# RWKV pass: K and V of a chunk turned token-major two steps later than A and B

**Profiler page.** How to read it: one execution, slowest core, us unless ns; L and a number is a source line. 1 busy time by engine, 2 the same in 40 slices (tenths; PEclk the granted TensorE clock), 3 DMA queues, 4 the chain that set the end, 5 groups by cost and what they waited for, 6 DMA issues and landing times.

```text
span 3023.9 us, 85757 instructions; the slowest of 8 cores (2995.9 to 3023.9 us)
## 1 busy us (share of the span) xinstructions
PE 2182.3 (72%) x35553; PEld 1318.0 (44%) x35684; DVE 1703.6 (56%) x2826; ACT 1720.2 (57%) x3460; POOL 728.6 (24%) x1180
## 2 busy tenths in 40 slices
PE   2567776776767777766666676646887477999997
PEld 1355445554545555554444444423333133333343
DVE  2566556654666556565666655633333185757574
ACT  3677767776767667666656655455444252535231
POOL 0322213321222113121221111032443530212121
PEclk9778878788778777877787777768999699878899
DMA  5000001000110110000000001051322880111101
GB/s 147 29 30 3 30 30 31 17 16 30 31 30 3 30 30 10 17 16 16 16 16 16 16 2 36 17 152 33 74 60 44 144 133 28 47 42 43 41 28 42
DMA packets 57018, 119.34 MB, mean 39 GB/s; under 512 B 7008, under 2 KB 30560, under 8 KB 56640
## 3 DMA queue, kind: packets, MB, share of 16 engines
q1 hardware_dynamic: 26112, 93.96, 9.4%
q0 software_dynamic: 30528, 19.90, 5.2%
HBM read 116.42 MB, written 17.30 MB: 44 GB/s over the span
## 4 chain that ended last, share of the span: by engine, by line
PE 40%; DVE 23%; ACT 21%; issue 11%; DMA 2%; POOL 2%; POOLq 1%; SPq 0%; DVEq 0%; ACTq 0%
PE pb L510 11%; PE pcq L543 6%; PE pcq L1636 4%; ACT utok L727 2%; DVE TT L948 2%; PE pcq L1248 2%; PE pcq L1628 2%; DVE NL L937 2%; PE pb L1636 2%; PE pb L1257 2%; PE pb L1208 2%; DVE At L921 2%; DVE t L923 2%; PE pbf L561 1%; ACT NL L800 1%
## 5 line engine op out<-in xcount | busy, mean ns | idle before, releaser
L510 PE MATMUL pb<-uT,w_in_bf 128*128 128x256 bf16 (+2 forms) x1815 | 350.4, 353 | 58.3 <-ACT lwbuf L738 38.1
L747 ACT ACTIVATE tmp<-pb,pc 128x256 f32<-128x256 f32 (+2 forms) x234 | 131.8, 567 | 256.9 <-PE pb L510 256.5
L510 PEld LDWEIGHTS pb<-uT,w_in_bf 128*128 128x128 bf16 x1872 | 189.2, 108 | 203.3 <-issue 107.2
L948 DVE TENSOR_TENSOR TT<-pcq,TT 128x512 bf16<-128x512 f32 x325 | 209.7, 683 | 89.9 <-PE pcq L543 88.9
L543 PE MATMUL pcq<-NL 64*64 64x64 bf16 x9360 | 221.4, 205 | 45.1 <-DVE S L976 22.7
L1628 PE MATMUL pcq<-u2T,wu 128*128 128x512 bf16 x914 | 236.5, 414 | 18.0 <-DVE hal L1731 13.9
L1043 POOL COPY carry<-tmp 128x1 f32<-128x1 f32 x234 | 43.4, 186 | 849.9 <-ACT tmp L747 849.3
L543 PEld LDWEIGHTS pcq<-NL 64*64 64x64 bf16 x9360 | 196.6, 120 | 108.8 <-issue 102.7
L543 PE MATMUL pcq<-TT,NL 64*64 64x64 bf16 x5200 | 150.2, 205 | 82.0 <-ACT NL L800 42.1
L800 ACT ACTIVATE NL<-pcq 128x512 bf16<-128x512 f32 x325 | 190.3, 598 | 8.4 <-PE pcq L543 7.5
L543 PEld LDWEIGHTS pcq<-TT,NL 64*64 64x64 bf16 x5200 | 126.7, 120 | 117.0 <-issue 104.5
(11 more groups left out here) (247 smaller groups left out, 5350.1 us busy)
## 6 DMA issues: line engine op xcount, KB each, us to landing
xb<-xl SPq DMA_DIRECT2D x65, 512.0 KB, 3.8
hb<-hmid SPq DMA_DIRECT2D x33, 512.0 KB, 3.6
wu<-w_up POOLq DMA_DIRECT2D x176, 64.0 KB, 3.2
xbc<-xl SPq DMA_DIRECT2D x18, 512.0 KB, 6.6
hmid<-xrc SPq DMA_DIRECT2D x17, 512.0 KB, 3.2
out<-hb SPq DMA_DIRECT2D x16, 512.0 KB, 2.7
w_dn_bf<-w_down POOLq DMA_DIRECT2D x22, 256.0 KB, 20.7
kbuf<-w_in SPq DMA_DIRECT2D x4, 896.0 KB, 5.8
```

What stands on the lines that cost most here:

```text
L510: ins = e.matmul(b[:, 0:W], w_in[:, dk, cc * 128:(cc + 1) * 128], uT[:, dk, 0:W], start=(dk == 0), stop=(dk == 7))
L747: ins = e.activation(out=tmp[z % 2][:, 1:W + 1], in_=ringP["pj", t, cc][:, 0:W], func=AF.Copy, scale=pc[:, MU + cc:MU + cc + 1])
L948: ins = e.tensor_tensor(out=TT[x][n][:, :, :], in0=two(ringC["T", ch, lev]), in1=TT[x][o][:, :, :], op=ALU.add)
```

**Starting point.**

| what | value |
|---|---|
| time, median of 3 runs (range) | 3024.14 us (3009.0 to 3054.29) |
| the profiled execution: its own time | 3025.87 us |
| its span in the trace, slowest of 8 cores | 3023.9 us (cores 2995.9 to 3023.9) |
| TensorE matmul busy | 2182.3 us, 72% |
| VectorE busy | 1703.6 us, 56% |
| ScalarE busy | 1720.2 us, 57% |
| GpSimd busy | 728.6 us, 24% |
| chain that ended last, by engine | PE 40%, DVE 23%, ACT 21%, issue 11% |

**Reference program.**

```python
def rwkv7_step(S, inp):
    r, w, k, v, a, b = inp
    sa = jnp.einsum('bhij,bhj->bhi', S, a)
    S = S * w[:, :, None, :] + sa[..., None] * b[:, :, None, :] + v[..., None] * k[:, :, None, :]
    y = jnp.einsum('bhij,bhj->bhi', S, r)
    return S, y
...
xs = tuple(jnp.moveaxis(t, 1, 0) for t in (r_h, w_h, k_h, v_h, -kk, kk * a_h))
_, y = lax.scan(rwkv7_step, S0, xs)
```

**Patch.** In steps 0 and 1 TensorE transposes, and ScalarE copies, only A and B of the two chunks. K and V follow in steps 2 and 3. The same transposes and copies are done, of the same sizes. The order in which `ringT` hands out its two banks follows the new program order.

```diff
@@ rwkv_pe, delta
             for x, c in enumerate(cs):
                 ch = ch0 + c
-                if k == x:
+                if k in (x, x + 2):
+                    z = 0 if k == x else 1
                     q.wait_ge(*d_Bt[t, 3])
                     q.wait_ge(*d_Kt[t, 3])
-                    for z, pairs in enumerate(((At[p], Bt[p]), (Kt[p], Vt[p]))):
+                    for pairs in (((At[p], Bt[p]), (Kt[p], Vt[p]))[z],):
                         b = ringT.take(q, ("tk", ch, z), (tk, (ch, 2 * z + 1)))
                         for m, src in enumerate(pairs):
                             for hp in range(4):
@@ rwkv_act, delta
             for x, c in enumerate(cs):
                 ch = SBS[t][0] + c
-                if k == x:
-                    for m, dst in enumerate((A_tok[x], B_tok[par][x], K_tok[par][x], V_tok[par][x])):
+                if k in (x, x + 2):
+                    z = 0 if k == x else 1
+                    for m, dst in ((0, A_tok[x]), (1, B_tok[par][x])) if z == 0 else ((2, K_tok[par][x]), (3, V_tok[par][x])):
                         ins = e.activation(out=dst[:, :], in_=ringT["tk", ch, m // 2][:, (m % 2) * 512:(m % 2) * 512 + 512], func=AF.Copy)
                         tk.done(ins._wait_ge(*p_tk[ch, m // 2]), (ch, m))
                 if 3 <= k <= 7:
```

**Estimate beforehand.** No engine is full; a chain hopping between TensorE, ScalarE and VectorE bounds the RWKV pass. Per-pair terms of about +0.3 us or less over 33 pairs gave about +5 us on 3024: 3029 us, range 2988 to 3066 us.

**Outcome.** The kernel now needs 0.54% more time.

The kernel with the change takes 3021.88 us (median of 20 runs, 3015.64 to 3085.59), the kernel before 3011.41 us (20 runs). Some executions of either kernel are disturbed on one die; with the clearly disturbed ones left out the ratio is 1.0054, 95% interval 1.0030 to 1.0077: slower by half a per cent, some 16 us. By the bound of 2% that is no change.

What follows compares the result with a forecast made beforehand.

Steps and rivals of the forecast that it cites:

- the sum: Per pair -0.95 + 0.95 + 0.27 = +0.3 us in first pairs; over 33 pairs about +5 us on 3024.
- In step 0, Ap and what follows come 0.95 us earlier in a first pair: Step 0: copies of K and V no longer precede Ap, so TensorE's products waiting for Ap start about 0.95 us earlier.
- In step 3, eight transposes, 0.95 us, stand ahead of the first level, and wait 0.27 us for the bank that uT frees: Step 3: transposes before the first squaring level cost 0.95 us, plus 0.27 us waiting for the copy uT.
- In a second pair, step 1 gains some 1.0 us because the copies run straight into a table load: Step 1, superblock's second pair: four copies run into a table load on the chain; some 1.0 us expected gain.
- Second pairs sum to near 0 to +0.3 us: Gains and costs in a superblock's second pair nearly cancel, leaving near 0 to +0.3 us per pair.
- the way back: What the moved work costs in steps 2 and 3; in second pairs, step 2's copies were to delay Ap 0.95 us.
- the two copies ahead of Ap in step 2: Step 2, second pair, where ScalarE is busier: the moved copies delay Ap by 0.95 us; nearly free in first pairs.
- The strongest way to a slower end: Step 3's copies delay the levels in full in 33 pairs: some +70 us, 3095 us; slower by over 2%: chance 0.10.

**Why the prediction was right, and for the wrong reason.**

It forecast no change that counts, 3029 us, some 5 us over before, within 2988 to 3066 us. Measured were half a per cent more than before, some 16 us, 3021.88 us. The verdict and the range held. The account behind it did not: the cost came in another kind of pair and by another mechanism. That 3029 us lies near 3021.88 us is luck in part: the sum set out from 3024 us, a median of three runs, where twenty gave 3011.41 us, its terms per pair come to 6 to 10 us over 33 pairs rather than 5, and it missed two thirds of the loss.

**Main cause.** The change makes the 12 second pairs of the four-chunk superblocks longer, 37.60 to 38.75 us each on average. It takes 16 transposes out of their steps 0 and 1, TensorE is busy less there, and the granted clock falls, from a mean of 0.80 to 0.55, in the stretch behind: from the mask of the first chunk's products in step 1 to the first copy of the first squaring level in step 3, which took 7.17 us before and 9.09 us after. What shows it is a kernel in which the change was made in these pairs alone and TensorE did the moved transposes at their old place as well, thrown away: the clock was 0.97, the pairs 37.28 us, the time 0.9960 of before (0.9923 to 0.9997), where without the thrown-away work the same kernel had 0.55, 38.64 us and 1.0045 (1.0014 to 1.0076). Adding 192 useless transposes took 0.85% off. With them the whole change came to 0.9984 (0.9943 to 1.0026) instead of 1.0054. The granted clock in each microsecond of a second pair, counted from the end of the pair before, mean over 12 pairs and 8 cores:

```
us into the pair           0    1    2    3    4    5    6    7    8    9   10   11   12   13
before                   .99  .98  .78  .69  .69  .77  .88  .88  .88  .80  .68  .68  .72  .91
after                    .99  .97  .71  .55  .54  .54  .54  .55  .55  .55  .54  .54  .73  .96
second pairs alone       .98  .96  .75  .54  .54  .54  .53  .54  .54  .54  .52  .52  .68  .95
the same, thrown-away    .99  .99  .97  .97  .97  .97  .99  .99  .97  .83  .78  .78  .87 1.00
```

In the 6 us from 2 us before the pair's start to 4 us into it, TensorE was busy 4.1 us before the change, 3.25 us after it, and 4.1 us with the thrown-away transposes. These busy times do not account for the whole: the same 4.1 us went with a clock of 0.80 in the stretch before the change and of 0.97 with the thrown-away transposes, where the late transposes follow in the steps behind; why it was higher there is not shown. The Trainium skill, page "TensorE: Matmul & The Clock Gate", section "HAM oscillation — how this bites in real kernels", tells of a loop that idles in every round, loses its clock in every round and starts each next stretch throttled; the trace agrees that the clock can be lost anew in round after round: after the change it fell to 0.54 for nine microseconds on average, and 73 of the 96 second pairs ran the first part of the stretch at 0.55 or less. The idle time here is that of a thinner step, not of one long wait: TensorE was busy 3.25 of the 6 us. The same page, section "Part 4: PE-mode transpose", says that the full clock does not engage for transposes. Here the measurement differs: in the pair read the thrown-away transposes ran at a clock of 1.00 (four in 0.39 us, where four at the low level took 0.63 us), and they were all that was added when the clock rose from 0.55 to 0.97.

**The late work costs time only at the low clock.** Second pairs that ran a part of that stretch at one level can be compared by the median of its two parts (up to the second chunk's mask, and on to the first level's copy). At 2.4 GHz the old order took 3.45 + 3.35 = 6.80 us and the new one, with thrown-away work, 3.60 + 3.54 = 7.14 us: 0.34 us more, less than the 0.50 us gained ahead of the stretch. At 1.2 GHz the old order took 4.40 + 3.19 = 7.59 us and the new one 5.25 + 3.97 = 9.22 us: 1.63 us more, or 1.13 us net of that gain. So it takes both: the low clock alone cost the old order 0.79 us against the high one, and only 0.42 us against its own mean of 7.17 us, since 21 of its 96 pairs ran at the low level already; the moved work makes the rest, and at the high clock it costs nothing. An fp32 sum (2.07 us instead of 1.12 us) and eight transposes at half speed now stand in one line ahead of the second chunk's products. Putting the late work behind those products and the first level, with the thin steps 0 and 1 left as they were, did not help (1.0044, pairs of 38.68 us): the clock of the stretch was 0.61.

Point by point:

- *In step 0, Ap and what follows come 0.95 us earlier in a first pair.* Right: 0.92 us, and 0.94 us still at the first chunk's mask.
- *In step 3, eight transposes, 0.95 us, stand ahead of the first level, and wait 0.27 us for the bank that uT frees.* Right: in first pairs the lead of 0.85 us at the end of step 2 is a lag of 0.33 us at the first level's copy, 1.18 us against 1.22 us forecast; the wait behind uT shows as 0.35 us in one pair. The projection behind it hides the rest: the lag is 0.10 us one level later, and the pair ends 0.05 us earlier, where the sum had +0.3 us. Two-chunk pairs end 0.16 us earlier.
- *In a second pair, step 1 gains some 1.0 us because the copies run straight into a table load.* Wrong: the table load came earlier, but what follows it needs TensorE's fp32 sum, and this took 2.07 us at the low clock; ScalarE idled 1.24 us for it. The lead was 0.50 us at the first chunk's mask, and had become a lag of 0.84 us at the second chunk's.
- *Second pairs sum to near 0 to +0.3 us.* This is the step that failed: measured +1.15 us, 12 times. For the way back it had the two copies ahead of Ap in step 2, 0.95 us on ScalarE, and in that step no term for TensorE at all; the chain went through TensorE, whose sum and eight late transposes held up the second chunk's products, and VectorE idled 1.72 us for these. And it took durations as they stood in the pairs that were read, a first pair at a clock of 0.50 to 0.62 and a second pair at 1.00; that the clock itself hangs on the transposes to be moved was in no term.
- *The strongest way to a slower end is that step 3's copies delay the levels in full.* Not what happened: in first pairs all but 0.10 us of the lag was gone one level later. In second pairs, with copies and transposes placed behind Ap and the levels, the pairs stayed at 38.68 us.

What stays open: the pairs of the trace account for some 12 us of 16. The metric is the slowest of eight cores and the sum a mean over cores; where the other 4 us lie is not shown. Nor was it tried which of the two thinner steps makes the clock fall, or whether other work than transposes would hold it.

**What to carry to other kernels.**

Work on TensorE that nobody waits for can still be holding its clock: before moving or removing some, read the granted clock of the stretch behind it in several rounds of the loop, and if it stands at both levels from round to round, as here before the change, it may tip. Price a matmul chain at both levels, not at that of the round that was read. And test it with work thrown away at the old place, which here told the clock from the order in one run.

**What the runs showed that was not expected.**

- Useless work paid: with K and V late in the second pairs alone, the kernel with 192 transposes thrown away was 0.85% faster than without. Against the whole change, which does none of them, TensorE's matmul busy time fell from 2190.9 to 2169.0 us on the mean of cores 4 to 7.
- A lower mean clock alone tells nothing: in the two-chunk pairs it fell as well, from 0.75 to 0.72 over all cores, and they got no longer (79.54 and 79.38 us), and with K and V late everywhere but in the second pairs the time was 0.9989 of before.
- The mean duration of ScalarE's level copies back to back rose from 603 to 618 ns from before to after, which looks like a slower ScalarE. It is not: from start to start they are 480 ns apart in both traces. In a long row without idle time the recorded durations grow while the starts keep their pace:

```profile
616.83 0.60 ACT L797 ACTIVATE K_tok<-pbf 128x512 bf16<-128x512 bf16 x1
617.30 0.62 ACT L797 ACTIVATE V_tok<-pbf 128x512 bf16<-128x512 bf16 x1
617.78 0.63 ACT L802 ACTIVATE NL<-pcq 128x512 bf16<-128x512 f32 x1
618.26 0.64 ACT L807 ACTIVATE NL<-pcq 128x512 bf16<-128x512 f32 x1
618.74 0.65 ACT L815 ACTIVATE W<-pcq 128x512 bf16<-128x512 f32 x1
```

Starts 0.47 to 0.48 us apart, durations from 0.60 to 0.65 us: such rows are to be read by their starts.
